# Prompt attention contexts as three single-pass products of split values and probabilities, with the parts in the weights' ring

## The diff under test

The values (c_keys) and the turned probabilities are each split into a high part (rounded to float32r, the single-pass format) and a low part (the remainder), and each context product becomes three products: high x high, high value x low probability, low value x high probability. ScalarE writes the high parts of both banks, one after the other; VectorE then writes both low parts by subtraction. The values are split two key tiles at a time during the first four groups of cached pages. The new buffers don't fit beside the old: v_h, v_l and the low probabilities of even pairs lie in ring slots 0 to 3, 4 and 7, so that w_o's tiles 23 to 28 are loaded only when the contexts that use these slots are done. Two semaphores go (fold, meta_c) and their signals are counted on others.

```diff
...
@@ -219,7 +219,14 @@
     assert m_r.next <= split_at, (m_r.next, split_at)
 
     a_r = Region(memory, x_at)
-    pT, pT_meta = a_r("pT", [P, 2, NK, 2, P]), a_r("pT_meta", [META, 2, 2, P])
+    pTh = a_r("pTh", [P, 2, NK, 2, P], F32R)
+    pTl_odd, pT_meta = a_r("pTl_odd", [P, 2, NK, P], F32R), a_r("pT_meta", [META, 2, 2, P])
+
+
+    v_r = Region(memory, keep.next)
+    v_h, v_l = v_r("v_h", [P, NK, KV], F32R), v_r("v_l", [P, NK, KV], F32R)
+    pTl_even = v_r("pTl_even", [P, 4, NK, P], F32R)[:, 0:4:3]
+    pTl = (pTl_even, pTl_odd)
     ctx_r = Region(memory, split_at)
     ctxT = ctx_r("ctxT", [P, 2, H, TOK])
     t_r = Region(memory, x_at)
...
@@ -304,10 +311,13 @@
 
     def used(i):
 
+        if i < T_UKT - 5:
+            return S["proj"], i + 1
+
+        if T_O <= i + SLOTS < T_FF - 2:
+            return S["pv"], H // 2 - 1 if i + SLOTS == T_O else H // 2
         if i < T_UKT:
             return S["proj"], i + 1
-        if i < T_UV:
-            return S["qt_p"], 1
         if i < T_O:
             return S["uv"], H
         if i < T_FF:
@@ -730,8 +740,8 @@
             def turn_probs(hd):
                 pe.wait_ge(S["scaled"], hd + 1)
                 if hd:
-                    pe.wait_ge(S["p_c0"], hd)
-                    pe.wait_ge(S["p_c1"], hd)
+                    pe.wait_ge(S["p_h"], 2 * hd)
+                    pe.wait_ge(S["p_l"], 2 * hd)
                 for kt in range(NK):
                     nc.tensor.transpose(ps[:, 5 + kt // 4, (kt % 4) * P:(kt % 4 + 1) * P], prow[:, hd % 2, kt * P:(kt + 1) * P], ident[:])
                 pe.wait_ge(S["meta_s"], min(hd + 2, H))
@@ -752,17 +762,21 @@
                 if pair:
                     pe.wait_ge(S["ctx_c"], pair)
                 else:
-                    pe.wait_ge(S["meta_c"], 1)
-                for done in ("p_c0", "p_c1", "p_cm"):
-                    pe.wait_ge(S[done], 2 * pair + 2)
+
+                    pe.wait_ge(S["v_h"], 5)
+                    pe.wait_ge(S["v_l"], 4)
+                pe.wait_ge(S["p_h"], 4 * pair + 4)
+                pe.wait_ge(S["p_l"], 4 * pair + 4)
+                pe.wait_ge(S["p_cm"], 2 * pair + 2)
                 for rc in range(2):
                     if pair == H // 2 - 1 and rc:
                         turn_sample_context()
                     out = ps[:, 7, 2 * P * rc:2 * P * (rc + 1)].rearrange("p (h n) -> p h n", h=2)
                     for kt in range(NK):
                         lo = 0 if kt < SEEN_BY_BOTH else BLOCK
-                        nc.tensor.matmul(out[:, :, lo:P], c_keys[:, kt, rc * P:(rc + 1) * P], pT[:, pair % 2, kt, :, lo:P],
-                                         start=kt == 0, stop=False)
+                        high, low = pTh[:, pair % 2, kt, :, lo:P], pTl[pair % 2][:, :, kt, lo:P]
+                        for n, (v, p) in enumerate(((v_h, high), (v_h, low), (v_l, high))):
+                            nc.tensor.matmul(out[:, :, lo:P], v[:, kt, rc * P:(rc + 1) * P], p, start=kt == 0 and n == 0, stop=False)
                     last = nc.tensor.matmul(ps[:, 7, 2 * P * rc:2 * P * (rc + 1)], c_meta[:, rc * P:(rc + 1) * P],
                                             pT_meta[:, pair % 2].rearrange("p h n -> p (h n)"), start=False, stop=True)
                 last.then_inc(S["pv"], 1)
@@ -784,7 +798,7 @@
 
             def turn_sample_context():
                 pe.wait_ge(S["s_ctxn"], 1)
-                pe.wait_ge(S["fold"], 1)
+                pe.wait_ge(S["ident"], 3)
                 for rc in range(2):
                     last = nc.tensor.matmul(ps[:, 1, P + rc * HQ:P + (rc + 1) * HQ], s_ctx[:, rc * P:(rc + 1) * P], fold[:],
                                             start=True, stop=True)
@@ -1013,7 +1027,7 @@
                     root_heads(g - 1)
                 if g == AT_NEW + 1:
                     act.wait_ge(S["c_n"], latent_of(1))
-                    nc.scalar.activation(c_meta[:], c_sm[META_AT:META_AT + META, 0:KV], ACT.Copy).then_inc(S["meta_c"], 1)
+                    nc.scalar.activation(c_meta[:], c_sm[META_AT:META_AT + META, 0:KV], ACT.Copy).then_inc(S["v_h"], 1)
                 for j in mapped.get(g, ()):
                     act.wait_ge(S["pool_p"], mapped[g][-1] + 1)
                     keep_pooled(j)
@@ -1078,7 +1092,9 @@
                 if hd >= 4 and not of:
                     act.wait_ge(S["pv"], hd // 2 - 1)
                 nc.scalar.activation(pT_meta[:, pair, of, :], ps[0:META, 2, P:2 * P], ACT.Copy).then_inc(S["p_cm"], 1)
-                nc.scalar.activation(pT[:, pair, 0:4, of, :], ps[:, 5, :].rearrange("p (t n) -> p t n", t=4), ACT.Copy).then_inc(S["p_c0"], 1)
+                for b in range(2):
+                    nc.scalar.activation(pTh[:, pair, 4 * b:4 * b + 4, of, :], ps[:, 5 + b, :].rearrange("p (t n) -> p t n", t=4), ACT.Copy
+                                         ).then_inc(S["p_h"], 1)
 
             def copy_context(pair):
                 act.wait_ge(S["pv"], pair + 1)
@@ -1103,6 +1119,11 @@
                         s_root(g - 1)
                     if j == 1 and g == NG - 1:
                         exponential(0)
+                    if j == 2 and g < 4:
+                        if g == 0:
+                            act.wait_ge(S["kr_d"], ROTATED["done"])
+                            act.wait_ge(S["qt_p"], 1)
+                        nc.scalar.activation(v_h[:, 2 * g:2 * g + 2, :], c_keys[:, 2 * g:2 * g + 2, 0:KV], ACT.Copy).then_inc(S["v_h"], 1)
                 if g + 1 < NG:
                     s_rotary(g + 1)
             scale_probs(0)
@@ -1432,15 +1453,19 @@
                 dve.wait_ge(S["exp"], hd + 1)
                 nc.vector.reciprocal(rden[:, hd:hd + 1], den[:, hd:hd + 1]).then_inc(S["rden"], 1)
 
-            def copy_probs(hd):
-                dve.wait_ge(S["p_t"], hd + 1)
+            def low_probs(hd):
                 if hd >= 4 and not hd % 2:
                     dve.wait_ge(S["pv"], hd // 2 - 1)
-                nc.vector.tensor_copy(pT[:, hd // 2 % 2, 4:8, hd % 2, :], ps[:, 6, :].rearrange("p (t n) -> p t n", t=4)).then_inc(S["p_c1"], 1)
+                if hd == 0:
+                    dve.wait_ge(S["qt_p"], 1)
+                for b in range(2):
+                    dve.wait_ge(S["p_h"], 2 * hd + b + 1)
+                    nc.vector.tensor_tensor(pTl[hd // 2 % 2][:, hd % 2, 4 * b:4 * b + 4, :], ps[:, 5 + b, :].rearrange("p (t n) -> p t n", t=4),
+                                            pTh[:, hd // 2 % 2, 4 * b:4 * b + 4, hd % 2, :], ALU.subtract).then_inc(S["p_l"], 1)
 
             s_copy(0)
             dve.wait_ge(S["ident"], 2)
-            nc.vector.tensor_tensor(fold[:], ident[:, 0:HQ], ident[:, HQ:P], ALU.add).then_inc(S["fold"], 1)
+            nc.vector.tensor_tensor(fold[:], ident[:, 0:HQ], ident[:, HQ:P], ALU.add).then_inc(S["ident"], 1)
             dve.wait_ge(S["new_p"], 1)
             dve.wait_ge(S["cleared"], 5)
             nc.vector.tensor_tensor(prob[0:NNEW, NPAGE, :].rearrange("p (h q) -> p h q", h=H),
@@ -1465,6 +1490,10 @@
                                             AX.X, ALU.add).then_inc(S["s_ss"], 1)
                     if j == 1 and g + 1 < NG:
                         s_copy(g + 1)
+                    if j == 3 and g < 4:
+                        dve.wait_ge(S["v_h"], g + 2)
+                        nc.vector.tensor_tensor(v_l[:, 2 * g:2 * g + 2, :], c_keys[:, 2 * g:2 * g + 2, 0:KV], v_h[:, 2 * g:2 * g + 2, :],
+                                                ALU.subtract).then_inc(S["v_l"], 1)
                     if g == NG - 1 and j == 0:
                         mask_scores(0)
                         greatest(0)
@@ -1490,7 +1519,7 @@
             dve.wait_ge(S["rden"], 2)
             nc.vector.tensor_scalar(prow[:, 1, :], prow[:, 1, :], rden[:, 1:2], None, ALU.mult).then_inc(S["scaled"], 1)
             for hd in range(H):
-                copy_probs(hd)
+                low_probs(hd)
                 if hd == 3:
                     dve.wait_ge(S["s_lt"], 1)
                     dve.wait_ge(S["p_cm"], hd + 1)
```

More of the change, by code:

```diff
@@ L199, in program @@
     s_sq = s_r("s_sq", [P, 2, 2 * KV])
-    s_krT, s_rope, s_sum = s_r("s_krT", [P, 2, P]), s_r("s_rope", [P, 2, GT * HQ]), s_r("s_sum", [P, 2, GT * HQ])
-    s_krsq = s_r("s_krsq", [P, NPAGE, ROPE])
+    s_krT, s_rope = s_r("s_krT", [P, 2, P]), s_r("s_rope", [P, 2, GT * HQ])
+    s_krsq, s_sum = s_r("s_krsq", [P, NPAGE, ROPE]), s_r("s_sum", [P, 2, GT * HQ])
     mask = s_r("mask", [P, P * NK])
@@ L241, in program @@
     names = ("wq_in", "uq_in", "cols_in", "late_in", "tables_in", "xo_in", "wpm_in", "prefix_in", "mask_in", "kr_in", "stored", "y_stored",
-             "zeroed", "ident", "warm", "gqk", "fold", "index", "cleared",
+             "zeroed", "ident", "warm", "gqk", "index", "cleared",
              "xh", "wh", "sq", "xo", "xl", "wl", "sq_sum", "x_used", "lat_p", "q_a", "q_d",
@@ L247, in program @@
```

(4 more changed lines are left out.)

## The program it belongs to

```python
def prompt_attention(q, c_kv, k_r, w_uk, w_uv, g_kn_nope, g_kn_rope):
    k = mla_keys(c_kv, k_r, w_uk, g_kn_nope, g_kn_rope)
    v = jnp.einsum('btr,rhv->bthv', c_kv, w_uv)
    ...
        s = jnp.einsum('bqhd,bkhd->bhqk', qi, k, preferred_element_type=jnp.float32) * SCALE
        s = jnp.where(k_pos[None, :] <= q_pos[:, None], s, -jnp.inf)
        p = jax.nn.softmax(s, axis=-1).astype(v.dtype)
        return jnp.einsum('bhqk,bkhv->bqhv', p, v)
# then, for prompt and sample alike
    h = x + (g_pool * pool_out + g_att * attn_out) @ w_o
    z = jax.nn.relu(rms_norm(h, g_mlp) @ w_ff1)
    return h + (z * z) @ w_ff2
```

## The kernel as it stood

| | |
|---|---|
| time, median of 3 (lowest to highest) | 424.29 us (423.45 to 424.7) |
| profiled execution, its own time | 423.68 us |
| its span, slowest core; all cores | 421.9 us; 416.3 to 421.9 |
| mean granted TensorE clock of that core | 0.987 |
| busy share: PE / VectorE / ScalarE | 92% / 42% / 34% |
| context products (L764): busy, instructions | 24.6 us, 128 |
| w_uv products (L832), busy | 4.8 us |
| ring loads of 512 KB, median from issue to landing | 5.4 us |
| DMA from 284 us on, by slices of 10.5 us | 253 to 309 GB/s |

### One profiled run, no edit

How to read it: one execution, slowest core, us unless ns; L and a number is a source line. 1 busy time by engine, 2 the same in 40 slices (tenths; PEclk the granted TensorE clock), 3 DMA queues, 4 the chain that set the end, 5 groups by cost and what they waited for, 6 DMA issues and landing times.

```text
span 421.9 us, 7124 instructions; the slowest of 8 cores (416.3 to 421.9 us)
## 1 busy us (share of the span) xinstructions
PE 389.9 (92%) x2865; PEld 358.3 (85%) x2865; DVE 176.2 (42%) x402; ACT 144.2 (34%) x295; POOL 35.9 (9%) x65
## 2 busy tenths in 40 slices
PE   3799989698987699999999899999999999999997
PEld 3799978575877589999977667689999999999996
DVE  1466686224853246666676747343200000000002
ACT  2646312224653836455466556101200000000000
POOL 4000107301230220100100000000000000000000
PEclk9999999899999969999999999999999999999999
DMA  7993698982300165000000000009788888888851
GB/s 128 317 311 141 248 303 253 307 308 85 116 8 0 50 192 213 2 0 2 1 2 0 2 0 2 0 5 309 253 271 283 282 283 289 277 282 291 278 197 53
DMA packets 20112, 66.87 MB, mean 159 GB/s; under 512 B 2480, under 2 KB 4048, under 8 KB 19952
## 3 DMA queue, kind: packets, MB, share of 16 engines
q1 hardware_dynamic: 18320, 60.97, 43.5%
q0 software_dynamic: 1760, 5.45, 4.7%
HBM read 65.59 MB, written 0.82 MB: 157 GB/s over the span
## 4 chain that ended last, share of the span: by engine, by line
PE 63%; issue 14%; DVE 10%; ACT 8%; DMA 2%; POOL 1%; SPq 0%; DVEq 0%; ACTq 0%; POOLq 0%
PE ps L862 14%; PE ps L871 14%; PE ps L469 6%; PE ps L585 5%; PE ps L764 4%; PE ps L844 4%; DMA x_raw<-in_xT 2%; PE ps L532 2%; PE ps L546 2%; DVE st L1282 2%; PE ps L777 2%; ACT hsq L922 2%; PE ps L736 1%; PE ps L482 1%; PE ps L693 1%
## 5 line engine op out<-in xcount | busy, mean ns | idle before, releaser
L862 PE MATMUL ps<-hg,ring 128*128 128x136 f32 x512 | 64.4, 279 | 0.0
L871 PE MATMUL ps<-z,ring 128*128 128x136 f32 x512 | 64.2, 279 | 0.0
L862 PEld LDWEIGHTS ps<-hg,ring 128*128 128x128 f32 x512 | 61.6, 190 | 0.0
L871 PEld LDWEIGHTS ps<-z,ring 128*128 128x128 f32 x512 | 61.5, 190 | 0.0
L585 PE MATMUL ps<-xg,ring 128*128 128x136 f32 (+1 forms) x320 | 44.4, 292 | 10.7 <-ACT pooled_out L953 6.6
L585 PEld LDWEIGHTS ps<-xg,ring 128*128 128x128 f32 x320 | 41.7, 195 | 13.2 <-issue 12.6
L1557 DVE SCALAR_TENSOR_TENSOR z<-ps,rstd_h 128x136 f32<-128x136 f32 x32 | 9.5, 300 | 100.3 <-PE ps L862 100.3
L1141 ACT ACTIVATE z<-z 128x136 f32<-128x136 f32 x32 | 10.0, 316 | 102.8 <-PE ps L871 101.4
L1098 ACT ACTIVATE s_sq<-ps 128x512 f32<-128x512 f32 x32 | 19.0, 597 | 31.2 <-PE ps L694 27.3
L764 PE MATMUL ps<-pT,c_keys 128*128 128x256 f32 (+1 forms) x128 | 24.6, 345 | 0.4 <-DVE pT L1439 0.4
L764 PEld LDWEIGHTS ps<-pT,c_keys 128*128 128x128 f32 x128 | 21.2, 190 | 3.5 <-issue 1.5
(11 more groups left out here) (245 smaller groups left out, 677.5 us busy)
## 6 DMA issues: line engine op xcount, KB each, us to landing
ring<-in_stream SPq DMA_DIRECT2D x95, 512.0 KB, 5.4
x_raw<-in_xT SPq DMA_DIRECT2D x7, 552.0 KB, 8.3
w_raw<-in_w_lat SPq DMA_DIRECT2D x8, 336.0 KB, 9.3
w_uq<-in_w_uq SPq DMA_DIRECT2D x1, 1152.0 KB, 9.8
x_own<-in_xT SPq DMA_DIRECT2D x1, 544.0 KB, 6.9
wq<-in_w_uk SPq DMA_DIRECT2D x1, 512.0 KB, 7.5
wpm<-in_w_pool_map SPq DMA_DIRECT2D x1, 512.0 KB, 8.9
mask<-in_mask SPq DMA_DIRECT2D x1, 512.0 KB, 3.6
```

Source lines behind the costliest of these rows:

```text
L862: last = nc.tensor.matmul(ps[:, 3 + f % 3, 0:TOK], slot(w1_tile(f))[:, k * P:(k + 1) * P], hg[:, k, :], start=k == 0, stop=k == KD - 1)
L871: last = nc.tensor.matmul(ps[:, j // 3, (j % 3) * TOK:(j % 3 + 1) * TOK], slot(w2_tile(f))[:, j * P:(j + 1) * P], z2[:, f % 2, :], start=f ...
```

## Timing with the edit

Change in run time: +2.2%.

The changed kernel takes 434.19 us (median of four, 432.7 to 439.62) against 424.5 us (423.45 to 424.7): a ratio of 1.0219, 95% interval 1.0173 to 1.0266. It is slower by 9.3 us on the ratio. Two of its four executions (433.9 and 439.62 us) fell into a slower state of the chip, in which part of the cores run at a lower clock, and the ratio leaves them out. Each core's span divides as follows (us from stage to stage, first instruction of each on TensorE; from the traces of both kernels).

What follows compares the result with a forecast made beforehand. It took TensorE to bound the attention stage. Products -1.8, waits +5.8, values' split +0.2 and late loads 0 made +4.2 us, 428.4 us; as some waits overlap, it predicted 428.0 us, range 423.0 to 432.0.

Steps and rivals of the forecast that it cites:

- The waits: Attention stage: turned probabilities usable about 1.2 us later per head, delaying TensorE at the four pairs, +5.8 us in all.
- The products' saving: Context products on TensorE: 24 single-pass instructions take 2.8 us per half where 16 float32 took 3.00, times 8: -1.8 us.
- The fear that narrow single-pass products take four passes: Context products: narrow single-pass ones might run at float32's four passes (0.21 us), giving 435 us; no separate chance given.
- the hope that they cost half: 128-column products at 0.06 us give 3.6 us more; with half the new waits hidden, about 421.5 us; faster given 0.16.
- The split of the values: Splitting the values in the pages' stage, where VectorE and ScalarE have room, was put at +0.2 us.
- the late loads: Output weights load only after the contexts; value-up-projection (4.8 us) and first output tile cover the first load (5.4 us): 0.
- The step that the queue moves an output weights' tile faster than TensorE uses one: Output projection: after the first load the queue stays ahead of TensorE's use of tiles, so late loads cost 0.

## Review

### Why the prediction was right in direction and too small

It forecast 428.0 us (range 423.0 to 432.0), 3.7 us above the 424.3 us known then; the time was 434.2 us, 9.7 us above the 424.5 us measured beside it. The main cause of the outcome: the change makes TensorE wait for the probabilities' low parts, and the waits bring its clock to half. The kernel before with only ScalarE's second copy and VectorE's two subtractions added took 432.55 us (ratio 1.0175), and the changed kernel with the low parts left out and the copies as before, ScalarE's and VectorE's side by side, took 426.13 us (ratio 1.0016). Both ratios are to the kernel before, run beside them.

The work goes head by head: TensorE turns (transposes) the probabilities of one of the eight heads, ScalarE and VectorE bring them into SBUF, and after every second head the contexts of that pair follow (pairs 0 to 3).

**The waits, right.** I walked the order of work and put +1.1, +1.8, +1.9 and +1.0 us on the four pairs, 5.8 us in all, from a chain that is about 1.2 us longer for each head. In the changed kernel with unused products put into its waits, so that the clock stayed full, the starts of TensorE's work show +1.0, +1.7, +2.1 and +0.6 us, 5.5 us. The long maximum over the cache scores (3.79 us on VectorE) did stand ahead of head 2's subtractions: the wait before head 3's turn is 2.18 us, from 1.35.

**The clock, the step that failed: it was not in the sum at all.** I took every duration from rows at full clock and added waits as if they changed nothing else. In the kernel before, TensorE waits at most 1.36 us at a time in this stage and all cores keep 2.4 GHz through it. After, behind a wait of 2.15 to 2.18 us, five of eight cores fell to 1.2 GHz for 6.8 us, and all eight once more for 3.4 us near the waits of 0.73, 0.40 and 1.59 us around head 5. With unused products put into the waits, no core fell and the stage took 64.2 us in place of 65.0 (three cores) and 67.5 (five): the clock cost 3.3 us on those five, the slowest core among them. So 5.5 us of waits, 0.6 us saved and 3.3 us of clock make the 8.1 us by which the stage grew on the slowest core. Without the clock's share the forecast's range would have held: 424.3 + 5.5 - 0.6 is 429.2 us, and with the waits filled the kernel took 429.18 us.

The Trainium skill, page "TensorE: Matmul & The Clock Gate", section "The HAM clock gate", says that the half clock is the default, that activity brings the full one, and that the monitor is not in step with the kernel, so that the same kernel runs differently. This case agrees: waits of the same 2.15 to 2.18 us were followed by the fall on five cores and not on three.

**The products' saving, right in sign and mis-sized.** I put -1.8 us on it, from 2.8 us for a half of a context against 3.00, times 8; it came to 0.09 us at most times 8, 0.7 us. (The working itself gives 0.21 times 8, 1.7 us, and its total 428.5 us, not 428.4.) The two figures were not of one kind. The 2.8 us were added up from spacings, 0.12 us with 256 columns and 0.11 us with 128, and these were right. The 3.00 us were read from start to start, and hold about 0.2 us that lie around the product of the meta keys: it starts 0.21 us behind a product of 128 columns, where 0.11 is the rule, and behind it one start comes 0.1 us late. The changed kernel has the same two delays (0.21 us, and 0.22 us where 0.12 is the rule), so that its half takes 2.91 us; going between float32 and single-pass products adds nothing to them.

Product by product, one of float32 with 256 columns took 0.43 us and the three single-pass ones 0.36; with 128 columns float32 took 0.22 us and the three 0.33. In a half of a context five products gain 0.07 us each and three lose 0.11, and one narrow product behind a wide one starts 0.05 us early. The changed kernel with the copies as before had a stage 0.5 us shorter than the 59.4 us of before. The fear that narrow single-pass products take four passes (0.21 us) did not come true, nor did the hope that they cost half: products of 16 and of 128 columns with the same 128x128 weights both start every 0.11 us, which fits the loading of the weights setting the pace. The Trainium skill, the same page, section "LDWEIGHTS (loading the stationary operand)", gives a load's time in ns as its columns / 1.2, which makes 107 ns an estimate for 128 columns; the 112 ns measured from start to start agree with that as the floor. Section "Back-to-back issue gap" of the same page of the Trainium skill has about 81 ns for a sustained stream of 128-column products; it does not hold for these float32r products, and the measurement decides.

**The split of the values, 0 and not 0.2 us; the late loads, right with a thin margin.** The pages' stage kept 68.3 to 69.3 us. The step that the queue moves an output weights' tile faster than TensorE uses one was no safe reading: at the 253 to 309 GB/s of the kernel before a tile takes 1.7 to 2.1 us, and TensorE used one in 1.9 us. One core of eight waited 0.3 us for a tile in the changed kernel, and one 1.2 us in the run with the copies as before.

**What stays open.** On six of eight cores of the changed kernel the last stores ended 4.7 to 5.3 us after the first of them was issued, on the other two and before 3.4 to 3.7 us. It is about 1.2 us of the 8.9 us by which the slowest core's span grew, beside the stage's 8.1 us (its front part was 0.4 us shorter). The changed kernel with the copies as before shows 4.7 to 5.5 us on four cores; with unused products in the waits, and the same ring, no core does (3.4 to 3.6 us), nor in the kernel before with the longer chain (3.4 to 3.6 us). So it is no fixed cost of the change; no run says what it is. That the loss of clock follows from the waits is shown by filling them; which of the three waits around head 5 brings the second fall was not separated.

### What to carry to other kernels

Splitting a float32 product into three single-pass ones saves only what its column count allows: with 256 columns 0.36 us in place of 0.43, with 128, where each costs the 0.11 us that 16 columns cost too, 0.33 us in place of 0.22. Here the gain was 0.7 us of the 24 us that these products took. In such a sum, take both sides from start to start or both from spacings. Before trading it for more work of other engines, count from the row of the producer how much later its output is usable and walk that delay through the next waits. Then add the clock: where TensorE's waits grow past those that the trace shows at full clock, look for the granted clock stretch by stretch and not at the busy share, which was 10.00 of 10 us in a stretch at 0.66 of the clock.

### What the runs showed of the hardware that was not expected

- Waits of 2.15 to 2.18 us inside a stage that is otherwise full were followed on five of eight cores by 6.8 us at 1.2 GHz. Waits of 2.0 us (the kernel before with the longer chain) were so on five of eight, of 1.5 us (the copies as before; 3.4 us of half clock) on one of eight, of 1.35 us on none. Unused products in the waits kept 2.4 GHz on all eight cores and made the kernel 5 us faster than without them.
- With a 128x128 weight load for each, single-pass products started every 0.12 us with 256 columns and every 0.11 us with 128. A float32 product is two instructions, 0.22 us apart with 256 columns and 0.11 us with 128, so the wide one costs 0.43 us and the narrow one 0.22.
- Going from a single-pass product to a float32 one costs nothing that the traces show: the float32 product of 16 meta keys starts 0.21 us behind a 128-column product where 0.11 us is the rule, whether that one is single-pass (the changed kernel) or float32 (the kernel before).
- The second 128-column product of a run started 0.06 us after the first (228.18 to 228.24 us in the trace of the changed kernel) and the later ones every 0.11 us. That fits a load that had run ahead under the wide product before it and then set the pace; this reading is argued, not shown.
